# Modulation of the first channel half summed first, and a new order of the first unit's products, in a one-core decoder block

## The diff under test

The second channel half's w_ada columns are all loaded behind the first's, in groups with one semaphore each, and VectorE sums each half in eight instructions of half the width. TensorE turns, and ScalarE evicts, blocks 8 to 11 (needed for t1) ahead of 4 to 7; of the first unit's blocks VectorE evicts 13 and 15 in place of 4 and 5. The first unit's products run in the order 0, 3, 2, 5, 1, 4, 6, and its PSUM bank follows the product's number; h21 and h12 change places in SBUF for the first token half. The last two transposes stand ahead of the first product, where four stood behind it.

```diff
...
-FIRST_ORDER = (0, 1, 2, 3, 5, 4, 6)
-TURN_BANK = ((0, 1, 2, 3, 4, 5, 0, 1, 2, 3, 2, 3, 4, 0, 1, 2), tuple(q % 5 for q in range(16)))
-WHOLE = 4
+FIRST_ORDER = (0, 3, 2, 5, 1, 4, 6)
+TURN_ORDER = ((0, 1, 2, 3, 8, 9, 10, 11, 4, 5, 6, 7, 12, 13, 14, 15), tuple(range(16)))
+TURN_BANK = ((0, 1, 2, 3, 2, 3, 4, 5, 4, 5, 0, 1, 0, 1, 0, 1), tuple(q % 5 for q in range(16)))
 COLS = 64
-ADA_GROUPS = (((4, 5), (6, 7)), ((4, 5, 6), (7,)))
-EVICT_V = ((4, 5), (0, 1, 2, 3, 8, 9, 10, 11))
-EVICT_A = ((0, 1, 2, 3, 8, 9, 10, 11, 6, 7, 12, 13, 14, 15), (4, 5, 6, 7, 12, 13, 14, 15))
+ADA_GROUPS = ((0, 1), (2, 3, 4), (5, 6), (7,))
+EVICT_V = ((13, 15), (0, 1, 2, 3, 8, 9, 10, 11))
+EVICT_A = ((0, 1, 2, 3, 8, 9, 10, 11, 12, 14, 4, 5, 6, 7), (4, 5, 6, 7, 12, 13, 14, 15))
 OUT_SLOT = {0: 3, 2: 6, 1: 7, 3: 8}
+FIRST_OUT = {0: 5, 1: 6, 2: 7, 3: 8}
...
+def job(n):
+    u, j = divmod(n, PER)
+    return (u, FIRST_ORDER[j]) if u == 0 else (u, j)
+def place(u, j):
+    return FIRST_ORDER.index(j) if u == 0 else j
+def bank(n):
+    u, j = job(n)
+    return j % 2 if u == 0 else n % 2
...
-            h12, h22, t2 = two(0), two(2), two(4)
-            operand = (h11, h21, t2, h11, h12, h22, h21)
+            h22, t2 = two(2), two(4)
+            quarters = ((h11, two(0), h21, h22), (h11, h21, two(0), h22))
+            operand = [(a, b, t2, a, c, d, b) for a, b, c, d in quarters]
...
-            def load_ada(k):
-                sp.dma_start(ada[k][:, :], ada_v[:, k, 0:2 * D]).then_inc(ada_in[k], 16)
             def load_ada_half(m, k):
-                group = [k in ks for ks in ADA_GROUPS[m]].index(True)
-                sp.dma_start(ada_half(ada[k], m), ada_half(ada_v[:, k, 0:2 * D], m)).then_inc(ada_in[WHOLE + 2 * m + group], 16)
-            for k in range(WHOLE):
-                load_ada(k)
-                load_x(0, 4 + k)
-            for k in range(WHOLE, KD):
+                sp.dma_start(ada_half(ada[k], m), ada_half(ada_v[:, k, 0:2 * D], m)).then_inc(ada_in[4 * m + ada_group(k)], 16)
+            for k in range(KD):
                 load_ada_half(0, k)
+                if k in (1, 3, 4, 5):
+                    load_x(0, 4 + (1, 3, 4, 5).index(k))
             load_w1(0)
+            for k in range(2):
+                load_ada_half(1, k)
             load_w2(0)
-            for k in range(WHOLE, KD):
+            for k in range(2, KD):
                 load_ada_half(1, k)
             load_w2(1)
...
             act.wait_ge(ones_set, 3)
             for t in range(8):
                 root_x(0, t)
-            high(0)
             act.wait_ge(mod_ready, 1)
             for kk in range(2):
                 for q in (2 * kk, 2 * kk + 1):
                     evict(0, q)
                 high_h(0, kk)
-            for q in (8, 9):
+            for q in (8, 9, 10, 11):
                 evict(0, q)
+            high(0)
+            for kk in range(2):
+                high_h(3, kk)
             for n in range(1, LEAD):
                 high(n)
-            for q in (10, 11):
+            act.wait_ge(mod_ready, 2)
+            for q in (12, 14, 4, 5):
                 evict(0, q)
-            act.wait_ge(mod_ready, 2)
-            for q in (6, 7):
-                evict(0, q)
-            for kk in range(2):
-                high_h(1, kk)
-            for q in range(12, 16):
-                evict(0, q)
-            for kk in range(2):
-                high_h(2, kk)
             for n in range(SLOTS):
-                u, j = divmod(n, PER)
-                if n and n - 1 < PRODUCTS and (n - 1) % PER in COPIED:
+                if n and n - 1 < PRODUCTS and job(n - 1)[1] in COPIED:
                     copy_out(n - 1)
                 if n + LEAD < PRODUCTS:
                     if made(n + LEAD):
                         high(n + LEAD)
                     else:
                         load_weights(n + LEAD)
-                if n < 4:
+                if n == 2:
+                    for q in (6, 7):
+                        evict(0, q)
+                if n < PER - 2:
                     for kk in range(2):
-                        high_h(FIRST_ORDER[3 + n], kk)
-                for b, off in OUT_SLOT.items():
+                        high_h(FIRST_ORDER[2 + n], kk)
...
-            def add_ada(k):
-                dve.wait_ge(ada_in[k], 16)
+            def add_ada(m, k):
+                dve.wait_ge(ada_in[4 * m + ada_group(k)], 16 * len(ADA_GROUPS[ada_group(k)]))
+                to, part = ada_half(ada_acc, m), ada_half(ada[k], m)
                 if k == 0:
-                    ts(ada_acc[:, :], ada[0][:, :], c_act[:, 0:1], None, ALU.mult).then_inc(ada_used, 1)
+                    ts(to, part, c_act[:, 0:1], None, ALU.mult).then_inc(ada_used, 1)
                 else:
-                    dve.wait_ge(ada_used, k)
-                    stt(ada_acc[:, :], ada[k][:, :], c_act[:, k:k + 1], ada_acc[:, :], ALU.mult, ALU.add).then_inc(ada_used, 1)
-            def add_ada_half(m, k):
-                group = [k in ks for ks in ADA_GROUPS[m]].index(True)
-                if k == ADA_GROUPS[m][group][0]:
-                    dve.wait_ge(ada_in[WHOLE + 2 * m + group], 16 * len(ADA_GROUPS[m][group]))
-                dve.wait_ge(ada_used, k + m * (KD - WHOLE))
-                stt(ada_half(ada_acc, m), ada_half(ada[k], m), c_act[:, k:k + 1], ada_half(ada_acc, m), ALU.mult, ALU.add).then_inc(ada_used, 1)
+                    dve.wait_ge(ada_used, KD * m + k)
+                    stt(to, part, c_act[:, k:k + 1], to, ALU.mult, ALU.add).then_inc(ada_used, 1)
...
-            for k in range(WHOLE):
-                add_ada(k)
-                norm_x(0, 4 + k)
-            for k in range(WHOLE, KD):
-                add_ada_half(0, k)
+            for k in range(KD):
+                add_ada(0, k)
+                if k in (1, 3, 4, 6):
+                    norm_x(0, 4 + (1, 3, 4, 6).index(k))
+            finish_mod(0)
+            for k in range(2):
+                add_ada(1, k)
             low(0)
-            finish_mod(0)
-            for k in range(WHOLE, KD):
-                add_ada_half(1, k)
             for kk in range(2):
                 low_h(0, kk, 0, operand_part(0, kk))
-            low(1)
+            for k in range(2, 5):
+                add_ada(1, k)
+            for kk in range(2):
+                t1(0, kk)
+            for k in range(5, 7):
+                add_ada(1, k)
+            for kk in range(2):
+                low_h(3, kk, 0, operand_part(3, kk))
+            add_ada(1, 7)
+            for n in range(1, LEAD):
+                low(n)
             finish_mod(1)
             dve.wait_ge(mod_ready, 2)
-            for q in (4, 5):
+            for q in (13, 15):
                 evict(0, q)
-            low(2)
-            t1(0, 0)
-            for kk in range(2):
-                low_h(1, kk, 0, operand_part(1, kk))
-            t1(0, 1)
             for kk in range(2):
                 t2_(0, kk)
-            for kk in range(2):
-                low_h(2, kk, 0, operand_part(2, kk))
             for n in range(SLOTS):
-                if n and n - 1 < PRODUCTS and (n - 1) % PER in SUMMED:
+                if n and n - 1 < PRODUCTS and job(n - 1)[1] in SUMMED:
                     add_out(n - 1)
                 taken = [hs for hs in att_slot(n)[:1] if hs[0] == 0]
                 for half, s in taken:
                     end_units(half, s)
                 if n + LEAD < PRODUCTS and made(n + LEAD):
                     low(n + LEAD)
-                if n == 0:
+                if n == 2:
                     for kk in range(2):
                         t3(0, kk)
-                if n == 2:
+                if n in (0, 1, 2, 4, 5):
+                    j = FIRST_ORDER[2 + (0, 1, 2, 4, 5).index(n)]
...
             def modulate(m):
-                pe.wait_ge(ada_used, KD + m * (KD - WHOLE))
+                pe.wait_ge(ada_used, KD * (m + 1))
                 pe.wait_ge(ones_set, 3)
-                for s in range(2):
-                    for y in range(KD * s + KH * m, KD * s + KH * m + KH):
-                        last = mm(gb[m][:, y:y + 1], ada_acc[:, y * P:(y + 1) * P], ones[:, :], start=True, stop=True)
+                for y in mod_columns(m):
+                    last = mm(gb[m][:, y:y + 1], ada_acc[:, y * P:(y + 1) * P], ones[:, :], start=True, stop=True)
                 last.then_inc(mod_summed, 1)
...
             turn_columns()
-            for q in range(6):
+            for q in TURN_ORDER[0][0:6]:
                 turn_x(0, q)
             modulate(0)
-            for q in range(6, 12):
+            for q in TURN_ORDER[0][6:14]:
                 turn_x(0, q)
             modulate(1)
+            for q in TURN_ORDER[0][14:16]:
+                turn_x(0, q)
             for n in range(SLOTS):
                 for part in range(2):
...
                         attention_ahead(*att_at[n, part])
                     if (n, part) in att_behind:
                         attention_behind(*att_behind[n, part])
```

(167 more changed lines are left out.)

1 line of the change is left out of this document (removed).

## The computation

```python
mod = silu(c) @ w_ada + b_ada                 # (1, 1024) @ (1024, 3072)
shift, scale, gate = split(mod, 3)
h = rmsnorm(x, g_pre) * (1 + scale) + shift   # x is (2048, 1024)
p = h @ w_in                                  # (1024, 8704), float32
# p is split into four token mixers (pooling, HGRN2, short convolution,
# differential attention), their SiLU gates and the merge gates
merged = sum over 4 branches of sigmoid(m_g) * (y_branch @ w_merge_branch)
out = merged @ w_out
x = x + gate * rmsnorm(out, g_post)
```

## The kernel as it stood

| | |
|---|---|
| median of 3 runs | 2366.16 us (2365.43 to 2372.01) |
| the profiled execution's own time | 2364.7 us |
| its span | 2362.9 us |
| busy, TensorE / VectorE / ScalarE / GpSimd | 2228.2 (94%) / 1455.3 (62%) / 1165.0 (49%) / 848.5 (36%) us |
| mean granted clock | 0.979 |
| DMA in 10 to 20 us and 20 to 30 us | 417 and 398 GB/s |
| granted clock in 30 to 40, 40 to 50, 60 to 80, 90 to 100 us | 0.50, 0.67, 0.67, 1.00 |
| TensorE busy in 20 to 30, 30 to 40, 60 to 70, 70 to 80, 80 to 90 us | 0, 4.96, 5.47, 6.82, 10.00 us |

### Its profile

One profiled execution on the slowest core, in us unless ns is written; L12 is line 12 of the kernel. 1 busy time (PEld: TensorE's weight loads), 2 busy tenths in 40 slices (PEclk: granted clock), 3 DMA queues, 4 the chain that ended last, 5 costly groups with the idle time before them and its releaser, 6 DMA issues. The chain is left out here.

```text
span 2362.9 us, 35142 instructions
## 1 busy us (share of the span) xinstructions
PE 2228.2 (94%) x11573; PEld 1850.6 (78%) x11573; DVE 1455.3 (62%) x2649; ACT 1165.0 (49%) x2448; POOL 848.5 (36%) x747
## 2 busy tenths in 40 slices
PE   4799999999999999998999999999999968899998
PEld 3687788887777777787888888888888856687886
DVE  7766787748787784435776666444555435375571
ACT  5654566645655544344666665344535244444351
POOL 1222333327666651111222222133434216254452
PEclk7899999999999999999999999999999989999999
DMA  7779888788877778756666464588778765555562
GB/s 270 286 232 326 270 251 267 238 296 287 274 258 274 252 260 332 239 155 205 183 187 178 148 203 148 185 277 255 231 242 259 222 250 228 168 216 197 185 227 63
DMA packets 336940, 544.82 MB, mean 231 GB/s; under 512 B 26592, under 2 KB 216448, under 8 KB 331904
## 3 DMA queue, kind: packets, MB, share of 16 engines
q1 hardware_dynamic: 306528, 432.56, 54.6%
q10 hardware_dynamic: 30240, 110.11, 14.8%
HBM read 326.04 MB, written 221.77 MB: 232 GB/s over the span
## 5 line engine op out<-in xcount | busy, mean ns | idle before, releaser
L1785 PE MATMUL gb<-h_hi,w_both 128*128 128x512 f32 x1904 | 778.2, 409 | 48.5 <-DVE o L1319 20.2
L1787 PE MATMUL gb<-h_hi,w_both 128*128 128x512 f32 x1904 | 750.7, 394 | 0.0
L1786 PE MATMUL gb<-h_lo,w_both 128*128 128x512 f32 x1904 | 748.3, 393 | 0.0
L1785 PEld LDWEIGHTS gb<-h_hi,w_both 128*128 128x128 f32 x1904 | 361.6, 190 | 129.7 <-issue 53.0
L1787 PEld LDWEIGHTS gb<-h_hi,w_both 128*128 128x128 f32 x1904 | 360.7, 189 | 79.2
L1786 PEld LDWEIGHTS gb<-h_lo,w_both 128*128 128x128 f32 x1904 | 362.1, 190 | 66.3 <-issue 0.2
L1008 ACT ACTIVATE o<-gb 128x512 f32<-128x512 f32 x272 | 161.8, 595 | 344.3 <-PE gb L1787 294.7
L1073 ACT ACTIVATE C_prob<-C_sc,C_negm 128x512 f32<-128x512 f32 (+3 forms) x320 | 198.7, 622 | 226.8 <-DVE C_negm L1407 217.9
L876 POOL TENSOR_TENSOR C_prob<-C_prob,C_cf 128x512 f32<-128x512 f32 (+3 forms) x160 | 160.5, 1028 | 374.7 <-DVE C_cf L1429 369.8
L1319 DVE TENSOR_TENSOR o<-gb,o 128x512 f32<-128x512 f32 x204 | 140.2, 687 | 211.3 <-PE gb L1787 209.8
L1309 DVE TENSOR_TENSOR w_both<-w,w_both 128x512 fp32r<-128x512 f32 x190 | 172.2, 907 | 137.7 <-ACT w_both L985 137.6
(11 more groups left out here) (234 smaller groups left out, 3731.3 us busy)
## 6 DMA issues: line engine op xcount, KB each, us to landing
wS_scratch<-w_both SPq DMA_DIRECT2D x210, 512.0 KB, 3.8
w_both<-wS_scratch ACTq DMA_DIRECT2D x210, 512.0 KB, 4.5
w<-in_w_in_dram SPq DMA_DIRECT2D x76, 512.0 KB, 5.0
gT_scratch<-o SPq DMA_DIRECT2D x128, 256.0 KB, 4.9
D_gate<-gT_scratch SPq DMA_DIRECT2D x32, 1024.0 KB, 4.9
pT_scratch<-o SPq DMA_DIRECT2D x80, 256.0 KB, 4.3
D_wm_stage<-wm_scratch SPq DMA_DIRECT2D x32, 640.0 KB, 6.0
C_qt<-qB_scratch SPq DMA_DIRECT2D x128, 128.0 KB, 3.5
```

The source lines that it names most:

```text
L1785: mm(to, hi[:, k, :], h_hi[j][:, k, :], start=(fresh and k == 0), stop=False, skip_group_check=True)
L1786: mm(to, hi[:, k, :], h_lo[j][:, k, :], start=False, stop=False, skip_group_check=True)
L1787: last = mm(to, lo[:, k, :], h_hi[j][:, k, :], start=False, stop=(k == KH - 1), skip_group_check=True)
```

## On the chip

Change in run time: +0.63%.

The changed kernel takes 2381.19 us (median of 6 runs, 2377.82 to 2385.9), the kernel before 2367.12 us beside it. The ratio is 1.0063, 95% interval 1.0048 to 1.0078: 14 us slower. The profiled execution's span is 2379.0 us, 16.1 us more than before, and nearly all of that arises in the first 100 us: TensorE is busy for 42.28 us of them against 57.03 before (14.8 us less), while its busy time over the whole span is 2228.9 us against 2228.2.

A forecast was written before the change was run, and what follows sets the result against it. The prediction took the start to be bound by DMA, then VectorE, and TensorE from 80 us. The 5 us gained were outweighed by sums, a stall and a late first product: 2366 + 5 = 2371 us, range 2362 to 2378.

The forecast's parts named there:

- VectorE's list as the path: In the start, the kernel was said to be bound first by DMA and then by VectorE.
- the sums' 5.3 us: Behind the first modulation, eight half-width sums of 1.33 us instead of four: 5.3 us more VectorE work.
- the stall for the first weights' high part: ScalarE makes it after eight evictions and two splits, at about 41 us; VectorE waits some 5 us.
- a shift of the first unit passes to the end nearly whole: From the start to the kernel's end: the first unit's shift was to reach the final time almost undiminished.
- the gain of an earlier modulation to be given back: In the start, 5 us from loading 2 MB less was to be lost to more VectorE work.
- TensorE for the limit from 80 us on: Behind the start, from 80 us, TensorE and no longer DMA or VectorE was to bound the kernel.
- the sum behind the first modulation: VectorE's sums, stall and splits up to the seventh product, which was to start 4 to 6 us later.
- The first modulation: In the start, the first evictions were to come forward from 37.7 us to about 33 us.
- The first product: Behind the second modulation and two transposes on TensorE, it was to start at about 62 us, not 46.99.
- The last low part: On VectorE, the last operand's low part was to end at about 91 us and not at 79.8.
- The seventh product: On TensorE, it was to start at about 90 us and not at 85.42, 4 to 6 us later.
- slower by over 0.3%: For the whole kernel's time, the outcome of a slowdown beyond 0.3%, given a chance of 0.30.

## Looking back

### Why the kernel became slower, and why the prediction fell short

**The cause.** The change made the kernel 14 us slower (2381.19 us against 2367.12) because it lengthened VectorE's serial list in the start, the path there, by eight half-width sums of w_ada behind the first modulation where there were four, and by a stall of 6.3 us, in which it waits for ScalarE to copy the high part of the first weights (the low part, which VectorE makes, is what that copy leaves). VectorE makes the low part of every product's operand, and the last of seven was ready at 96.6 us and not at 79.8. With the load and the sums of row blocks 0 to 3 put back whole, and the first weights' high part back ahead of the evictions, but all else as changed, the kernel took 2369.11 us, 3.7 us above the kernel before beside it (2365.39), where the changed one was 14.1 us above; so about 10 of the 14 us went, and the seventh product started 9.6 of its 13.7 us earlier. With the high part moved and four sums put in the stall, the halves kept, it took 2373.04 us, 7.7 us above the kernel before; the seventh product started 6.1 us earlier than in the changed kernel. The 3.7 us that are left were not taken apart. They lie in what stayed as changed, the product order, evictions and transposes; the traces show there a wait of 2.09 us of VectorE for a transpose and one of 1.87 us for ScalarE, but no run removed either.

**The account.** All terms are differences between the two traces, in us, for VectorE's last low part: first sums done earlier -2.4 (30.9 against 33.3); stalls behind them +12.2 (16.8 against 4.6); sums behind the first modulation +4.7 (10.0 against 5.3); the remainder +2.3: together 16.8. The rows put the remainder down to two weight splits, one addition and four small instructions that now stand ahead of that low part. Instructions that ran longer than usual are no part of the difference: before, a pair of 4.53 us at 70.12 and a split of 1.76 us at 33.21 lost as much as the pairs of 4.51 and 3.42 us do now. Before, the seventh product started 5.6 us after its low part was done, since TensorE was still on the sixth; now it starts 2.5 us after, since an addition on the same bank comes behind the low part. 16.8 - 5.6 + 2.5 is the 13.7 us by which it starts later.

**Steps of the prediction that held.** It named VectorE's list as the path, the sums' 5.3 us (4.7 measured, as one of the eight is a plain product of 0.75 us), the stall for the first weights' high part (5 forecast, 6.3 measured), and that a shift of the first unit passes to the end nearly whole (13.7 us in, 14.1 us in the medians). It also took the gain of an earlier modulation to be given back, the right direction. One limit: it took TensorE for the limit from 80 us on, and that is not so. Before the change TensorE is busy for 6.74 us of 100 to 110 us, at 401 GB/s of DMA, and a gain of 2.2 us at the seventh product alone, by moving one addition, was gone by 120 us.

**Steps that failed: the sizes in the sum behind the first modulation.** The path was right. Each step below was forecast too short.

- The first modulation was to come forward from 37.7 to about 33 us. It came at 35.6. Two megabytes less had to be loaded, but the sums' loads share one semaphore per group, and VectorE stood idle for 2.53 us up to 19.76 us until blocks 2 to 4 were all in. Its last normalisation of x took 1.71 us beside a GpSimd instruction and not 0.75. And TensorE's list has the transposes of blocks 8 and 9, which wait for that x at 29.7 us, ahead of the modulation: its matmuls start 0.6 us behind the last sum. All three are read from the trace alone; no run took them away.
- The first product was to start at about 62 us; it started at 66.0. The end of the sums came at 59.2 (57 forecast), and behind it come in series the matmuls (3.6 us), the scale and shift, an eviction and the transposes into the freed banks, 6.8 us in all from 59.2 us. By itself that start costs nothing: with the first product moved back to 47.25 us the seventh started at 99.34.
- The last low part was to end at 91 us; it ended at 96.6. Besides the 2 to 4 us carried over, VectorE waited 1.87 us for ScalarE, whose next weights' high part stood in its own list behind the last operand's high parts and a table load of 1.28 us, and two pairs of splits took 4.51 and 3.42 us and not 2.36.
- The seventh product was put at about 90 us, 4 to 6 us later than before, though its operand was to be ready at 91: the sum contradicted itself, and by its own terms should have said at least 5.6. It also left out the addition of the sixth product, which frees the bank that the seventh uses and stands behind the last low part on VectorE. That is worth 2.2 us of the seventh product's start, as the kernel with the addition moved ahead shows (96.93 us), though not of the kernel's time.

So the sum said +5 and the chip +14, outside the range of 2362 to 2378 us. The seventh product started 9.1 us later than forecast: 5.6 us are the last low part (96.6 against 91), 1 us is the sum's contradiction (90 against 91), and 2.5 us lie between that low part and the product, where the addition stands. The case that came, slower by over 0.3%, had been given a chance of 0.30.

**A row that misleads.** The changed kernel's largest wait among the products is 9.0 us of TensorE, put down to VectorE's addition into o. It invites the reading that bank turnover is the cause. With the addition moved ahead the wait was still 6.55 us, put down to h_lo, and the time 2382.14 us. The length of a wait tells how late its end was against the product in front, not what made the kernel slower: with the high part early, the same wait was 8.97 us in a kernel 8 us faster.

The Trainium skill, page "TensorE: Matmul & The Clock Gate", section "Step-by-step: what each phase is for", says that only weight loads are pulled ahead and matmuls stay in program order. The trace agrees: the first product's operand was ready at 46.9 us, and it ran at 66.0, behind a modulation that waited 14.24 us; put ahead of that modulation in TensorE's list, it ran at 47.25.

### What to carry to other kernels

Splitting a load so that its first half is ready earlier pays only by what the engines behind it can use; here it came 2 us earlier and cost 4.7 us of additional VectorE work on the path. When work is moved earlier on one engine, check each in-order list it waits on: here one copy of 0.64 us behind eight evictions on ScalarE cost VectorE 6.3 us. And price such a change by walking to the instruction that the slack ends at, with the additions and bank waits in it: here three slips of 1 to 6 us all fell to the same side.

### What the runs showed of the hardware

VectorE's instructions and GpSimd's slow each other, and it is not always the same one that loses. In the changed kernel a pair of operand splits on VectorE, each an instruction with two inputs, took 4.51 us where other such pairs take 2.35; GpSimd's timeline shows what ran beside it:

```profile
75.87 6.20 POOL L904 TENSOR_TENSOR s<-w 128x512 f32<-128x512 f32 x1 [14.07 <-DVE w_both L1354]
82.21 1.54 POOL L907 TENSOR_TENSOR w<-w,w 128x512 f32<-128x512 f32 x1
83.83 2.14 POOL L911 TENSOR_TENSOR s<-w 128x512 f32<-128x512 f32 x1
```

GpSimd's subtraction at 75.87 took 6.20 us where the one at 60.54 us, with VectorE idle, took 1.26, while VectorE's pairs at 75.71 and 77.98 kept their 2.35 us each. Beside the next two (1.54 and 2.14 us) VectorE's pair took 4.51 us. The Trainium skill, page "SBUF — State Buffer", section "Who interferes with whom", says that a tensor_tensor with both inputs in SBUF contends with GpSimd's reads. The trace agrees, and shows the loss falling now on one engine, now on the other.
